# Expert layers: tokens gathered for two pairs of experts in one product, and 16 weight buffers in place of 19

## The edit

The tokens of pairs 2 to 7 are gathered for two pairs at once. `HN` is split once, in pair 0, in a high part (`HN_HIGH`, in the place of the two `OWN` slots) and a low part (in the place of `HN`), both in the round format. In pairs 1, 3 and 5 `tokens_of_two` multiplies both with a matrix for four experts, 256 columns a product, and adds them up in PSUM; `taken` copies the result in four parts to two `XE` buffers, the second in `HT[:, 6:8]`. Pair 1's own tokens are still gathered alone, in pair 0, in full precision (`second_tokens`). Pairs 2, 4, 6 and 7 gather nothing, and the last pair's `keep_busy` goes. The copy to `HI` is made in two halves, each with a signal of its own. ScalarE's and VectorE's loops over pairs are written out.

The weight slots become 16: those in `OWN` and the one in two pieces (`wk(2, 2)` and `HT[:, 6:8]`) go, the rest keep their buffers under new numbers.

```diff
-MOE_R = 19
+MOE_R = 16
...
-    OWN = sbuf("OWN", [P, 2 * MOE_W])
+    OWN = sbuf("OWN", [P, TT * D], parts=True)
...
                 prefetch(sp, mix_out[l], 2)
-                for u in range(OWN_SLOTS):
-                    moe_load(sp, l, u)
                 stream(sp, w, s["gates_in"])
...
-    IN_PIECES = {17: [(cst("dist", 0, 2 * TOK), 0), (R1, 2), (wk(19), 3)],
-                 18: [(wk(2, 2), 0), (HT[:, 6:8].rearrange("p a t -> p (a t)"), 2)]}
+    IN_PIECES = {15: [(cst("dist", 0, 2 * TOK), 0), (R1, 2), (wk(19), 3)]}
...
+    HOTS_OF_TWO = [wk(2 * b, 2).rearrange("p (t c) -> p t c", t=TT) for b in range(2)]
+    HN_HIGH = OWN[:, :].rearrange("p (t c) -> p t c", t=TT)
...
-    AHEAD_SLOTS = [(0, (12, 13)), (4, (10, 8)), (6, (9, 5)), (7, (6,))]
+    AHEAD_SLOTS = [(0, (10, 11)), (4, (8, 6)), (6, (7, 3)), (7, (4,))]
...
-                for u in (14, 15):
+                for u in (12, 13):
                     moe_load(sp, l, u)
                 sp.wait_ge(ple_filled, PLE_SIGNALS * l + 32 + 16 * PLE_EARLY)
-                moe_load(sp, l, MOE_R - 1)
                 sp.dma_start(PLE_FIRST, io["ple"][l, 0]).then_inc(ple_filled, 16)
...
+                def tokens_of_two(d, k):
+
+                    if k == 0:
+                        pe.wait_ge(s["hots"], d + 1)
+                    if k == 4:
+                        pe.wait_ge(s["x_out"], 4 * d - 1)
+                    out = bank(k // 2 % 2, k % 2 * 2 * P, 2 * P)
+                    for part in (HN_HIGH, HN):
+                        for t in range(TT):
+                            if d == 1 and k == 0:
+                                pe.wait_ge(s["tok_low"], 2 * t + 2)
+                            mm = nc.tensor.matmul(out, r(part[:, t, k * P:(k + 1) * P]), r(HOTS_OF_TWO[d % 2][:, t]),
+                                                  start=(part is HN_HIGH and t == 0), stop=(part is HN and t == TT - 1))
+                    if k % 4 == 3:
                         mm.then_inc(s["x_in"], 1)
...
+                    if first:
+                        tokens = second_tokens
+                    elif i % 2 and not final:
+                        tokens = lambda k: tokens_of_two(d, k)
+                    else:
+                        tokens = None
...
-                    if final:
-                        keep_busy(2, 5)
-                    else:
-                        token_step(i + 1, 1 - parity, 6)
-                        token_step(i + 1, 1 - parity, 7)
-                    pe.wait_ge(s["h_out"], i + 1)
+                        if k % 4 == 3:
+                            mm.then_inc(s["turned"], 1)
+                    if tokens:
+                        tokens(6)
+                        tokens(7)
                     for n in range(KD):
+                        if n in (0, 2):
+                            pe.wait_ge(s["h_out"], 2 * i + 1 + n // 2)
...
+                def taken(group):
+
+                    act.wait_ge(s["x_in"], 2 + group)
+                    k = group % 2 * 4
+                    both = PS[:, 0:2].rearrange("p b (k e c) -> p (b k) e c", k=2, e=2)
+                    for e in range(2):
+                        nc.scalar.activation(XE[e][:, k:k + 4], both[:, :, e], ACT.Copy).then_inc(s["x_out"], 1)
...
+                        for n in range(2 * TT):
+                            at = slice(n % 2 * TOK, (n % 2 + 1) * TOK)
+                            high_part(HN_HIGH[:, n // 2, at], HN[:, n // 2, at]).then_inc(s["tok_high"], 1)
...
+                        for n in range(2 * TT):
+                            dve.wait_ge(s["tok_high"], n + 1)
+                            at = slice(n % 2 * TOK, (n % 2 + 1) * TOK)
+                            low_part(HN[:, n // 2, at], HN[:, n // 2, at], HN_HIGH[:, n // 2, at]).then_inc(s["tok_low"], 1)
```

More of the change, by code:

```diff
@@ L2694, in build @@
     RING_AT = (2, 3, 4, 0, 1)
-    OWN_SLOTS, EARLY_SLOTS, FIRST_PIECES = 2, 2 + EARLY, 17
+    FIRST_PIECES = 15
     def moe_slot(u):
         j = u % MOE_R
[L2700 to L2703, removed]
+        if j < EARLY:
             return EXTRA[:, j * MOE_W:(j + 1) * MOE_W]
-        if j < 10:
-            j = RING_AT[j - EARLY_SLOTS]
+        if j < 8:
+            j = RING_AT[j - EARLY]
             return RING_FLAT[:, j * MOE_W:(j + 1) * MOE_W]
-        if j < 16:
-            return ar(4 * (j - 10), 4)
+        if j < 14:
+            return ar(4 * (j - 8), 4)
         return wk(4, 4)
-    IN_PIECES = {17: [(cst("dist", 0, 2 * TOK), 0), (R1, 2), (wk(19), 3)],
-                 18: [(wk(2, 2), 0), (HT[:, 6:8].rearrange("p a t -> p (a t)"), 2)]}
+    IN_PIECES = {15: [(cst("dist", 0, 2 * TOK), 0), (R1, 2), (wk(19), 3)]}
     def moe_piece(u, n):
@@ L2764, in load @@
             sp.dma_start(WR[:, :], io["router"][l]).then_inc(router_in, 16)
-            for u in range(OWN_SLOTS, EARLY_SLOTS):
+            for u in range(EARLY):
                 moe_load(sp, l, u)
@@ L2774, in hot_places, with hot_places_of_two, hots_of @@
                                        ALU.is_equal)
+    def hot_places_of_two(d):
+        out = HOTS_OF_TWO[d % 2].rearrange("p t (e c) -> p t e c", e=4)
+        places = PLACES[:, :, 4 * d:4 * d + 4].unsqueeze(3).to_broadcast([P, TT, 4, CAP])
+        return nc.vector.tensor_tensor(r(out), cst("place").unsqueeze(1).unsqueeze(1).to_broadcast([P, TT, 4, CAP]), places,
+                                       ALU.is_equal)
+    def hots_of(i):
+        if i < 2:
+            return HOTS[i]
+        return r(HOTS_OF_TWO[i // 2 % 2][:, :, i % 2 * P:(i % 2 + 1) * P]).bitcast(F32)
     def route(l, prev):
@@ L2794, in _ @@
                 sp.wait_ge(prev.s["o_banked"], KD)
-                for u in (7, 11):
+                for u in (5, 9):
                     moe_load(sp, l, u)
@@ L2948, in experts @@
         PAIRS = EXPERTS // 2
-        XE_FLAT = HT[:, 0:2].rearrange("p a t -> p (a t)")
-        XE = XE_FLAT.rearrange("p (k c) -> p k c", k=KD)
+        XE_FLAT = [HT[:, at:at + 2].rearrange("p a t -> p (a t)") for at in (0, 6)]
+        XE = [x.rearrange("p (k c) -> p k c", k=KD) for x in XE_FLAT]
         HID = SG = YH = HT[:, 4:6]
@@ L2974, in back_bank @@
             return (6, 7, 2, 3, 4, 5, 6, 7)[k]
-        with stage("used first_in first_out x_in x_out silu hidden turned h_out y_high y_low combs back added hots sel_in sel_out n_high n_low") as (block, s):
+        with stage("used first_in first_out x_in x_out silu hidden turned h_out y_high y_low combs back added hots sel_in sel_out n_high n_low tok_high tok_low") as (block, s):
             @block.sync
             def _(sp):
-                for u in (14, 15):
+                for u in (12, 13):
                     moe_load(sp, l, u)
                 sp.wait_ge(ple_filled, PLE_SIGNALS * l + 32 + 16 * PLE_EARLY)
-                moe_load(sp, l, MOE_R - 1)
                 sp.dma_start(PLE_FIRST, io["ple"][l, 0]).then_inc(ple_filled, 16)
@@ L2991, in _, with second_tokens @@
             def _(pe):
-                def token_step(i, parity, k):
+                def second_tokens(k):
                     if k == 0:
-                        pe.wait_ge(s["hots"], i)
+                        pe.wait_ge(s["hots"], 1)
                     for t in range(TT):
                         mm = nc.tensor.matmul(bank(k // 4, (k % 4) * P, P), HN[:, t, k * P:(k + 1) * P],
-                                              HOTS[parity][:, t], start=(t == 0), stop=(t == TT - 1))
+                                              HOTS[1][:, t], start=(t == 0), stop=(t == TT - 1))
                     if k == KD - 1:
+                        mm.then_inc(s["x_in"], 1)
+                def tokens_of_two(d, k):
[11 more added lines that the diff above has]
+                    if k % 4 == 3:
                         mm.then_inc(s["x_in"], 1)
@@ L3046, in back_step, with select, pair @@
                     nc.tensor.matmul(bank(b), r(YL[:, k // 4, at]), r(CM), start=False, stop=True).then_inc(s["back"], 1)
-                def select(parity):
+                def select(i):
                     for t in range(TT):
-                        mm = nc.tensor.matmul(bank(5, 0, EXPERTS + 1), HOTS[parity][:, t], AFID[:, t],
+                        mm = nc.tensor.matmul(bank(5, 0, EXPERTS + 1), hots_of(i)[:, t], AFID[:, t],
                                               start=(t == 0), stop=(t == TT - 1))
                     mm.then_inc(s["sel_in"], 1)
-                def pair(i, parity, first=False, final=False):
+                def pair(i):
+                    first, final = i == 0, i == PAIRS - 1
+                    d = (i + 1) // 2
+                    if first:
[4 more added lines that the diff above has]
+                        tokens = None
                     if first:
@@ L3059, in pair @@
                     else:
-                        pe.wait_ge(s["x_out"], i)
+                        pe.wait_ge(s["x_out"], 1 + 4 * (i // 2))
                     for k in range(KD):
@@ L3072, in pair @@
```

(69 more changed lines are left out.)

2 lines of the change are left out of this document (1 added, 1 removed).

## What the kernel has to compute

```python
def expert_choice_moe(h, w_router, w_gate_e, w_up_e, w_down_e):
    cap = EC_CAPACITY * s // N_EXPERTS                     # 2 * 512 / 16 = 64
    affinity = softmax(h @ w_router)
    top_aff, idx = top_k(swapaxes(affinity, 1, 2), cap)    # 64 tokens of each expert
    xe = h[bidx, idx]
    hid = silu(xe @ w_gate_e) * (xe @ w_up_e)              # 1024 -> 1024
    ye = hid @ w_down_e                                    # 1024 -> 1024
    return zeros_like(h).at[bidx, idx].add(ye * top_aff)
```

## Where the time went without the edit

| | |
|---|---|
| three timed runs | 3453.35, 3458.91, 3460.47 us (median 3458.91) |
| the profiled execution | 3456.18 us, its span 3454.4 us |
| mean granted clock of TensorE | 0.996 |
| busy share of the span | PE 98%, weight loads 68%, DVE 48%, ACT 34%, POOL 1% |
| DMA | 628.71 MB, mean 182 GB/s over the span |
| expert stage of the first layer | from about 1889 to 2342 us of the span |
| expert stage of the second layer | from about 2937 to 3389 us |

### Its profile

One profiled execution on the slowest core, in us unless ns is written; L12 is line 12 of the kernel. 1 busy time (PEld: TensorE's weight loads), 2 busy tenths in 40 slices (PEclk: granted clock), 3 DMA queues, 4 the chain that ended last, 5 costly groups with the idle time before them and its releaser, 6 DMA issues. The chain is left out here.

```text
span 3454.4 us, 43858 instructions
## 1 busy us (share of the span) xinstructions
PE 3385.2 (98%) x16930; PEld 2350.0 (68%) x16930; DVE 1656.5 (48%) x2803; ACT 1175.5 (34%) x1864; POOL 27.2 (1%) x24
## 2 busy tenths in 40 slices
PE   9999999999999999999999999999999999999998
PEld 7788888866788887757887444436756887444435
DVE  7765544468665636666334111117757334111116
ACT  6632223247532224356333000005356333100004
POOL 0000000000000000000001000000000001000000
PEclk9999999999999999999999999999999999999999
DMA  4232223220123222231227999993230226999994
GB/s 164 100 98 97 95 95 101 92 100 2 50 92 97 97 97 65 80 113 38 92 96 274 420 419 419 419 419 138 80 125 24 99 96 237 410 419 419 419 420 164
DMA packets 125599, 628.71 MB, mean 182 GB/s; under 512 B 14140, under 2 KB 15172, under 8 KB 80648
## 3 DMA queue, kind: packets, MB, share of 16 engines
q1 hardware_dynamic: 125448, 626.63, 47.7%
HBM read 621.25 MB, written 7.42 MB: 182 GB/s over the span
## 5 line engine op out<-in xcount | busy, mean ns | idle before, releaser
L459 PE MATMUL PS<-WK_r,RING_r 128*128 128x512 f32 x1312 | 512.7, 391 | 0.0
L457 PE MATMUL PS<-WK_r 128*128 128x512 f32 x856 | 337.0, 394 | 0.0
L458 PE MATMUL PS<-HT_r,WK_r 128*128 128x512 f32 x856 | 334.3, 390 | 0.0
L459 PEld LDWEIGHTS PS<-WK_r,RING_r 128*128 128x128 f32 x1312 | 245.7, 187 | 54.0
L451 ACT ACTIVATE WK_r<-RING 128x1024 fp32r<-128x1024 f32 x126 | 133.2, 1059 | 385.5 <-PE PS L459 377.0
L459 PE MATMUL PS<-AR_r,RING_r 128*128 128x512 f32 x624 | 242.7, 389 | 0.0
L457 PE MATMUL PS<-AR_r,RING_r 128*128 128x512 f32 x624 | 242.7, 389 | 0.0
L454 DVE TENSOR_TENSOR RING_r<-RING,WK_r 128x1024 fp32r<-128x1024 f32 x126 | 154.0, 1224 | 178.4 <-ACT WK_r L451 178.4
L454 DVE TENSOR_TENSOR RING_r<-RING,RING_r 128x1280 fp32r<-128x1280 f32 (+1 forms) x80 | 112.9, 1411 | 244.4 <-ACT RING_r L451 244.4
L454 DVE TENSOR_TENSOR RING_r<-RING,EXTRA_r 128x1024 fp32r<-128x1024 f32 x136 | 165.8, 1220 | 91.4 <-ACT EXTRA_r L451 91.4
L457 PE MATMUL PS<-EXTRA_r 128*128 128x512 f32 x528 | 205.8, 390 | 1.4 <-DVE RING_r L454 1.3
(11 more groups left out here) (503 smaller groups left out, 6120.4 us busy)
## 6 DMA issues: line engine op xcount, KB each, us to landing
AR<-moe SPq DMA_DIRECT2D x120, 1024.0 KB, 24.0
RING<-moe SPq DMA_DIRECT2D x100, 1024.0 KB, 21.7
EXTRA<-moe SPq DMA_DIRECT2D x60, 1024.0 KB, 19.4
RING<-ff_in SPq DMA_DIRECT2D x96, 512.0 KB, 3.3
OWN<-moe SPq DMA_DIRECT2D x44, 1024.0 KB, 19.3
RING<-branch SPq DMA_DIRECT2D x64, 640.0 KB, 3.8
RING<-ff_out SPq DMA_DIRECT2D x48, 512.0 KB, 3.3
RING<-mix_in SPq DMA_DIRECT2D x44, 512.0 KB, 3.3
```

Source lines behind the costliest of these rows:

```text
L457: nc.tensor.matmul(out, r(w_high), r(x_high), start=start, stop=False)
L458: nc.tensor.matmul(out, r(w_high), r(x_low), start=False, stop=False)
L459: return nc.tensor.matmul(out, r(w_low), r(x_high), start=False, stop=stop)
```

## Expected

The prediction took weight transfers (DMA at about 419 GB/s), not TensorE, to set the end of the expert stages. Per layer 5.0 + 0.35 - 1.0 = +4.35 us, +8.7 in two layers, gave 3466 us, range 3456 to 3474.

## Timing with the edit

The kernel needs nearly the same time, 0.25% more.

The changed kernel takes 3463.87 us (median of 11 runs, 3461.43 to 3467.78), the kernel before 3455.65 beside it (11 runs, 3451.16 to 3460.47). The ratio is 1.0025, with an interval of 1.0018 to 1.0033: slower by 8.2 us, between 6 and 11. The forecast was 1.0025, 3466 us in a range of 3456 to 3474.

A forecast was written before the change was run, and what follows sets the result against it.

The forecast's parts named there:

- The bound: Expert stages: weight transfers at about 419 GB/s set the end; TensorE's net relief of about 18 us a layer buys nothing.
- Gathers and cover: TensorE, expert stage: double gathers at 0.118 us a product save 22.6 us a layer; lost cover takes back 4.5.
- The first wait: Expert stage: TensorE first waits for a weight near unit 98, about 2100 in the first layer, not at 2278.
- Two units on the path: Expert stage's start: 14 weight units resident instead of 16, so two more to move at 2.5 us, +5.0 us a layer.
- The shorter queue at the start: Expert stage's start: the third lost slot leaves one request fewer queued; +0.35 us a layer, bounds 0 and 2.5.
- the sign that the prediction set: DMA dips below 400 GB/s in the expert stage's first 20 us would speak for the three-units rival.
- the rival of three units: Expert stage's start: the third lost slot counts too, 7.5 us a layer, 3473 us; chance 0.15.
- Pieces: Expert stage's transfers: fewer weight units come in pieces, which slow DMA; -1.0 us a layer, between -1.8 and +0.6.
- the sum of 4.35: Both expert stages: 5.0 + 0.35 - 1.0 = +4.35 us a layer, +8.7 us for two layers.
- The clock rival: Expert stages: TensorE, waiting more and without filler, falls to half clock; up to 91 us a layer, some 3640 us; chance 0.03.

The follow-up runs named there:

- e2: Kernel before, 19 slots, gathers of pairs 2 to 7 leaving out three of four products; expert stages 1.2 and 1.5 us shorter.
- e1: Kernel before with only the change's 16 slots, gathers as they were; its expert stages match the changed kernel's to 0.7 and 0.2 us.
- e5: Kernel before with three quarters of the bytes for each whole-buffer weight unit, TensorE's work the same; 3429.6 us, stage 442.4 us.
- e6: Changed kernel with three quarters of the bytes for each whole-buffer weight unit; 3391.2 us, stage 421.5 us.
- e3: Kernel before with all 19 slots, but weight units 16 and 17 asked for only when the expert stage begins; stages +5.2 and +5.5 us.
- e7: Kernel before with one more unit of each round asked for in three pieces (4, 2, 2 KB a partition); stages +2.6 and +1.1 us.

## Review

### Why the prediction was right, step by step

*The bound* was right: e2 against the kernel before takes 68 us off TensorE, the changed kernel against e1 some 42, and the stages get shorter by 2.7 and 0.9 us in all; e5 and e6 show the same gathers paying where the DMA engines have time to spare.

*Gathers and cover* were right in size: 0.12 us a product, and 20.9 us a layer at three quarters of the bytes, where 18 were worked out; so less cover was lost than the 4.5 us worked out. *The first wait* came at unit 101 instead of 98.

*Two units on the path*, 5.0 us a layer: e3 measures 5.2 and 5.5.

*The shorter queue at the start* was mis-sized: 0.35 us, and it is 2.2 and 2.5 by the windows of the two kernels, at the bound of 2.5 that I gave it. I followed the queue for the first 20 us only, on the requests of the kernel before. The second dip, 40 to 60 us into the stage, I did not see: there TensorE uses no unit for 6 us, the ring of 16 is full, and the third lost slot is missing too. By the sign that the prediction set, dips below 400 GB/s in the first 20 us, the rival of three units came: it named the right slot, the place of the first dip and nearly the size, 2.5 us a layer. Its 7.5 us a layer, which 5.3 and 2.4 nearly make, leaves out what fewer pieces give back.

*Pieces* were mis-sized the other way: -1.0 us. At e7's 0.21 a unit the eleven units that are left cost 2.3 us a layer, where 4.2 were read for before (19 units within the stage, 0.22 each): -1.9, just beyond the bound of -1.8. The lower end, half of 0.44, was the right choice and not two thirds. As e7's price is rough, so is this term.

5.3 + 2.4 - 1.9 = 5.8 us a layer, against 6.2 and 5.5 measured. The two errors had opposite signs, 2.0 and 0.9, so the sum of 4.35 was 1.5 us a layer short of the stages. That the timed 8.2 us lies so close to the sum's 8.7 is luck: at an equal mean clock the difference is 10.7 and 11.5.

*The clock rival* did not come: the grant is 1.00 in both long windows after, with waits of about 0.55 us for each unit and no filler. The Trainium skill, "TensorE: Matmul & The Clock Gate", section "HAM oscillation — how this bites in real kernels", speaks of multiplication in bursts between long waits for DMA. No run here shows that: the longest wait for a weight in the changed kernel's two stages is 1.3 us.

### What to carry to other kernels

When two engines are full at once, ask which one runs out of work first: look for the first wait, and for what the other does behind it. A ring of weight buffers does two things that are worth counting apart: what it holds when the stage starts need not be moved later, and its length is what bridges a stretch in which nothing is used up. Before giving up buffers for a cheaper computation, try the computation's saving alone, by leaving part of it out: one run says whether it can pay.

### What the runs showed of the hardware

Loads in pieces cost rate: a 1 MiB unit asked for in three pieces of 4, 2 and 2 KB a partition took some 0.21 us more of the stage than one of 8 KB. Whether the size of a piece or the number of requests costs that was not tried apart. The Trainium skill, "DMA: Bandwidth & Descriptors", section "Specifications", puts the least transfer for line rate at 512 B, by which these pieces would be free. The trace does not agree: it shows 398 GB/s behind 423, and e7 the time. A product of 256 columns in the round format, 0.12 us, costs about what a product of 128 columns costs in each of its two full-precision records (0.118).
